# Casting half of the MLP weight pieces from DRAM to DRAM, later first stores, and gated rows turned on TensorE, in a hybrid decoder block

## The chip, the cores and the metric

The kernel runs on the 8 cores of one Trainium2 chip. Each core takes one sequence of the batch (8192 rows of 1024) and computes all of it; nothing passes between cores. The metric is the device time of the slowest core, in microseconds. A profile is of one execution, on the slowest core.

## The reference

`x` is (8, 8192, 1024) float32. One layer does, per sequence:

```python
h    = rms_norm(x, norm1_g)
cols = h @ w_in                                   # 1024 x 4864
o_a  = hgrn2_branch(q, f, i, g)                   # gated linear recurrence, chunks,
                                                  # per-head norm, times silu(g)  -> 512
o_b  = swa_sink_attention(q, k, v)                # window 128, 8 heads, 2 kv heads -> 512
mixed = sigmoid(gate_a) * (o_a @ w_branch_a) + sigmoid(gate_b) * (o_b @ w_branch_b)
x    = x + mixed @ w_out
h2   = rms_norm(x, norm2_g)
u    = h2 @ w_up                                  # 1024 x 5632: gate, val
x    = x + (gelu(conv3(gate)) * val) @ w_down     # 2816 x 1024
```

## The kernel before

**Tiles and stages.** A sequence is cut into 16 tiles `t` of 512 rows, each in 4 blocks `b` of 128. Each tile goes through an attention stage (input products, recurrence, window attention, branch products, `w_out`) and an MLP stage (22 up pieces, 12 down pieces). The order in time is: attention of tiles 0 and 1 together, MLP of tile 0 with attention of tile 2, MLP of tile 1 with attention of tile 3, and so on.

**Weights.** The weights lie in DRAM as float32 in `wall`, cut into 61 pieces of 128 x 2048: 27 of attention (`a_names`) and 34 of the MLP (`f_names`: `up` 0 to 21, then `dn` 0 to 11). They do not stay in the core. A ring `wA` of 5 slots holds attention pieces, a ring `wF` of 5 slots holds MLP pieces (and 5 of the first attention pieces), and 3 slots `ef` hold the pieces `wo` 1 to 3 once. The first time a piece is needed POOL issues a DMA `wA<-wall` or `wF<-wall`, which casts to bf16 on the way (software queue, q0). SP then stores the bf16 copy from the slot to the DRAM scratch `wscr` (`wscr<-wA`, `wscr<-wF`), and all later tiles load the bf16 copy with `wA<-wscr` or `wF<-wscr` (hardware queue, q1). A slot is free for the next piece when its last product is done and, where it is stored, its store has landed. For the MLP, `kept_at` says when the store is made: pieces 0 to 17 are stored in tile 0, pieces 18 to 33 in tile 1. So pieces 18 to 33 are cast from `wall` twice: 34 loads from `wall` for tile 0, 16 more for tile 1.

**Order.** Each engine runs a list of steps written at build time. Every stream (a Python generator such as `sp_wF`, `pool_wF`, `pe_hg`) yields steps with a priority; a rehearsal with an own cost model lays them out in time, and the order it finds is then played as plain instructions, in order, on each engine (PE, ACT, DVE, POOL, and SP, which only issues DMAs). A `wait_ge` becomes a real wait of the engine's queue; a `not_before` shapes the order in the rehearsal and issues nothing (L118). An instruction that waits holds all that stand behind it on its engine.

**Gated rows.** In the recurrence the output of each block (`o`, bf16, in a `ba` buffer) has rows on the partitions, and the branch product needs columns there. `sp_oT` turns it with a DMA transpose into `gs` (for tile 1, `gs` lies in the `x1` buffers, so that the trace calls it `x`: `gs<-ba` and `x<-ba`). The branch products of tile `t` wait for all 4 blocks. Other turns in the first tiles (rows of `x`, keys `kt`) are done by TensorE with the identity `ident`, and copied from PSUM by ACT (L1346 and the copy `kt<-bank`).

**Start.** ACT issues the constants in the order `cft` (372 floats per partition), `cbt` (identity and scan mask), `gB[0]` (the norm's gain, 512 KB). Warm-up products on TensorE (L1027) need `cbt`. `sp_wAstore` may store the attention pieces from the moment that tile 1's rows `xn` have landed. All matrix products go through the helper `mm` (L694 to L697), the down products through L1704, ACT's operations through L121, DVE's and POOL's through L124 to L139, DMAs through L145.

## Time and profile before

| | us |
|---|---|
| median of 3 runs | 3701.06 |
| lowest, highest of the 3 | 3593.55, 4153.96 |
| the profiled execution, its own time | 3593.04 |
| span of its slowest core (core 2) | 3591.5 |
| spans of the 8 cores | 3567.4 to 3591.5 |
| PE busy on core 2 | 3518.5 (98% of the span) |
| DVE, ACT, POOL busy | 2239.3, 1917.7, 716.5 |

The profiled execution is 0.5 us under the lowest of the three runs; their median is 3.0% above it. Busy shares are of the span. The matrix products are pipelined, so the duration of one matmul (about 379 ns) is longer than its share of a busy engine.

### The profile page before, as it was taken

What the parts mean: (1) busy time and instruction counts of PE and PEld (TensorE: products, weight loads), DVE (VectorE), ACT (ScalarE), POOL (GpSimd) and SP (SyncE); (2) the same over time, 40 slices, a digit from 0 to 9 for tenths busy, and PEclk for the clock granted to TensorE, in tenths of its full rate; (3) what the DMA queues carried; (4) which work ended last, traced back from release to release, by engine and by line L of the source; (5) the groups of instructions that cost most, each with busy time, mean ns of one, the idle gap of its engine ahead of it and who ended that gap; (6) DMA issues with size and microseconds to landing.
All of it is one profiled execution on the core that took longest, in us unless ns stands there. A gap on an engine that the chain in (4) does not pass through costs nothing.

```text
span 3591.5 us, 61416 instructions; the slowest of 8 cores (3567.4 to 3591.5 us)
## 1 busy us (share of the span) xinstructions
PE 3518.5 (98%) x18102; PEld 1630.6 (45%) x18102; DVE 2239.3 (62%) x3769; ACT 1917.7 (53%) x2755; POOL 716.5 (20%) x1286
## 2 busy tenths in 40 slices
PE   7989999999999999999999999999999999999999
PEld 3434444444444444444444444444444444444444
DVE  5677456475766657666675766657667575666633
ACT  6646454463835547464563835547464464745521
POOL 2332202221122211212121122211212121122100
PEclk9989999999999999999999999999999999999999
DMA  9879979967787777877867787777777777777474
GB/s 218 168 208 238 161 198 246 261 205 212 205 237 207 218 216 211 226 209 230 219 210 204 220 238 207 209 209 217 227 205 241 207 215 212 219 226 219 166 214 147
DMA packets 412545, 763.64 MB, mean 213 GB/s; under 512 B 232512, under 2 KB 232896, under 8 KB 412224
## 3 DMA queue, kind: packets, MB, share of 16 engines
q1 hardware_dynamic: 400704, 719.51, 68.6%
q0 software_dynamic: 11088, 39.33, 7.7%
q8 instruction: 158, 2.59, 0.3%
q14 instruction: 163, 1.34, 0.2%
q10 hardware_dynamic: 432, 0.88, 0.1%
HBM read 633.24 MB, written 114.29 MB: 208 GB/s over the span
## 4 chain that ended last, share of the span: by engine, by line
PE 89%; DMA 7%; DVE 1%; issue 1%; SPq 1%; POOL 1%; ACT 0%; DVEq 0%; ACTq 0%; POOLq 0%
PE bank L696 70%; PE bank L1704 15%; DMA wscr<-wF 1%; DMA wF<-wall 1%; DMA wF<-wscr 1%; DMA xt<-x 1%; PE bank L1492 1%; SPq L145 1%; PE bank L1479 1%; DMA h2scr<-xs 1%; DMA x<-ba 0%; PE bank L1356 0%; PE bank L1366 0%; PE bank L1497 0%; PE bank L1367 0%
## 5 line engine op out<-in xcount | busy, mean ns | idle before, releaser
L696 PE MATMUL bank<-h2T,wF 128*128 128x512 bf16 x5632 | 1294.4, 379 | 8.5 <-DMA wF<-wscr 5.5
L696 PEld LDWEIGHTS bank<-h2T,wF 128*128 128x128 bf16 x5632 | 541.7, 98 | 669.2 <-issue 42.3
L696 PE MATMUL bank<-hT,wA 128*128 128x512 bf16 x2880 | 678.4, 380 | 7.8 <-ACT kt L121 3.2
L1704 PE MATMUL bank<-wF,act 128*128 128x512 bf16 x2816 | 651.4, 380 | 6.4 <-DMA wF<-wall 6.4
L130 DVE SCALAR_TENSOR_TENSOR ef<-bank,cft,ef 128x512 f32<-128x512 f32 x704 | 527.4, 749 | 110.9 <-ACT ef L121 72.2
L121 ACT ACT_TABLE_LOAD x395 | 506.8, 1283 | 111.5 <-PE bank L696 48.1
L121 ACT ACTIVATE ef<-bank,cft 128x512 f32<-128x512 f32 x352 | 272.9, 775 | 495.5 <-PE bank L696 472.4
L696 PEld LDWEIGHTS bank<-hT,wA 128*128 128x128 bf16 x2880 | 277.5, 98 | 343.0 <-issue 24.9
L1704 PEld LDWEIGHTS bank<-wF,act 128*128 128x128 bf16 x2816 | 274.4, 98 | 334.4 <-issue 10.7
L696 PE MATMUL bank<-wA,hT 128*128 128x512 bf16 (+1 forms) x2272 | 379.4, 317 | 4.6 <-DMA wF<-wall 4.1
L121 ACT ACTIVATE fa<-bank 128x512 f32<-128x512 f32 x336 | 198.0, 594 | 274.1 <-PE bank L696 252.7
L127 DVE TENSOR_TENSOR act<-ef,bank 128x512 bf16<-128x512 f32 x352 | 240.6, 684 | 163.9 <-PE bank L696 161.1
L696 PEld LDWEIGHTS bank<-wA,hT 128*128 128x128 bf16 x2272 | 187.1, 98 | 175.4 <-issue 8.1
L127 DVE TENSOR_TENSOR x<-bank,x 128x512 f32<-128x512 f32 x128 | 81.3, 686 | 288.0 <-PE bank L1704 288.0
L121 ACT ACTIVATE fa<-fa 128x512 f32<-128x512 f32 x320 | 201.2, 629 | 95.1 <-DVE gsum L127 79.2
L127 POOL TENSOR_TENSOR qst<-qst,mhalf 128x8 f32<-128x8 f32 x80 | 141.6, 1776 | 538.4 <-DVE qst L124 538.1
L121 ACT ACTIVATE xs<-xt 128x1024 bf16<-128x1024 f32 x128 | 134.5, 1055 | 194.0 <-DVE xt L130 159.2
L121 ACT ACTIVATE ef<-ef 128x512 f32<-128x512 f32 x352 | 219.7, 624 | 26.9 <-DVE ef L130 24.1
L139 POOL COPY ef<-halo 128x2 f32<-128x2 f32 x352 | 93.8, 266 | 628.6 <-DVE act L127 623.2
L696 PE MATMUL bank<-wA,mixT 128*128 128x512 bf16 x912 | 213.7, 380 | 0.0
L130 DVE SCALAR_TENSOR_TENSOR xs<-xt,nst,gB 128x1024 bf16<-128x1024 f32 x128 | 183.9, 1437 | 43.6 <-POOL nst L127 41.0
L139 POOL COPY halo<-ef 128x2 f32<-128x2 f32 x352 | 65.8, 187 | 568.1 <-DVE ef L130 567.7
(134 smaller groups left out, 3244.2 us busy)
## 6 DMA issues: line engine op xcount, KB each, us to landing
wF<-wscr SPq DMA_DIRECT2D x466, 512.0 KB, 4.8
wA<-wscr SPq DMA_DIRECT2D x378, 512.0 KB, 6.2
xt<-x SPq DMA_DIRECT2D x128, 512.0 KB, 7.4
x1scr<-xt SPq DMA_DIRECT2D x64, 512.0 KB, 3.0
x<-x1scr SPq DMA_DIRECT2D x64, 512.0 KB, 9.5
y<-x SPq DMA_DIRECT2D x64, 512.0 KB, 11.7
wF<-wall POOLq DMA_DIRECT2D x51, 512.0 KB, 11.6
wscr<-wF SPq DMA_DIRECT2D x37, 512.0 KB, 12.2
```

The costliest lines, as they stand in the source:

```text
L121: return self.h.activation(**kw)
L127: return self.h.tensor_tensor(**kw)
L130: return self.h.scalar_tensor_tensor(**kw)
L139: return self.h.tensor_copy(**kw)
L145: return self.h.dma_start(**kw)
L696: inst = h.matmul(bank, lhsT=lhsT(k), rhs=rhs(k), start=k == 0, stop=k == n - 1)
L1479: inst = h.matmul(cols(bank.ap), lhsT=kn[hs(kv), b + kb, :], rhs=A.qn[hs(kv), :, sl(b)], start=True, stop=True)
L1492: h.matmul(num[hs(kv)], lhsT=vt[:, b + kb, hs(kv)], rhs=BA.get("ep", t, b, kb, kv).ap, start=kb == keys_of(t, b)[0], stop=kb == 1)
L1704: inst = h.matmul(bank.ap, lhsT=act[:, c, sl(b)], rhs=w[:, c % 4 * 512:c % 4 * 512 + 512], start=c == 0, stop=c == NFC - 1)
```

## The change

It does four things.

1. `AWAY`: the MLP pieces 6, 8, ..., 32 (14 pieces) are no longer loaded by POOL into a slot. The new stream `pool_cast` casts them from `wall` straight to `wscr`, DRAM to DRAM, on the software queue; SP's `sp_wF` loads them from `wscr` in tile 0 already. In the rehearsal the casts come after the last attention piece (`CAST_FROM` 26) and one after the other (`DEEP` 1); in the program a cast waits for the cast four before it, and SP's load waits for its cast.
2. `kept_at` goes: the other 20 MLP pieces are cast once and stored in tile 0. In tile 1 all 34 come from `wscr`.
3. `sp_wAstore` is put, in the rehearsal, behind the landing of the attention piece `akv` (the seventh) instead of behind tile 1's rows.
4. The gated rows of tiles 0 and 1 (`PE_GS` 2) are turned by TensorE (`pe_oT`: 4 transposes into one bank) and copied by ACT (`act_oT`). At the start ACT first loads the identity alone (`idt`, 32 KB), then `gB[0]`, then `cft`, then the scan mask; the warm-up is 96 products of 128 columns where it was 26 of 512.

```diff
+CAST_FROM = 26
+AWAY = tuple(range(6, 34, 2))
+PE_GS = 2
...
+        def gs_ready(t, b):
+            return a_oT.at(t, b) if t < PE_GS else (s_oT[b], 16 * (t - PE_GS + 1))
...
-        kept_at = {n: 1 if n in f_names and f_names.index(n) >= 18 else 0 for n in pidx}
+        away = [f_names[i] for i in AWAY]
+        s_cast = [sem(f"cast_dma{i}") for i in range(4)]
...
         def stored(name):
-            t = kept_at[name]
-            return (home(t, name) if name in a_names else WF).get(t, name).done(1)
+            if name in away:
+                i = away.index(name)
+                return s_cast[i % 4], 16 * (i // 4 + 1)
+            return (home(0, name) if name in a_names else WF).get(0, name).done(1)
...
         # sp_wAstore
-                h.not_before(*XT.get("xn", 1, 3).done())
+                h.not_before(*w_att(0, "akv", 0).done())
...
         def sp_oT(h):
-            for t in range(ntile):
+            for t in range(PE_GS, ntile):
...
         def sp_wF(h):
-            for t in range(1, ntile):
+            for t in range(ntile):
                 for i, name in enumerate(f_names):
-                    if t <= kept_at[name]:
+                    if t == 0 and name not in away:
                         continue
...
         # sp_wFstore, and pool_wF in the same way: tile 0 alone, without the pieces away
+            for i, name in enumerate(f_names):
+                if name in away:
+                    continue
...
+        def pool_cast(h):
+            for i, name in enumerate(away):
+                yield 0, 0.9
+                n = piece_size(name)
+                h.not_before(*w_att(0, *a_names[min(CAST_FROM + i, len(a_names) - 1)]).done())
+                if i >= DEEP:
+                    h.not_before(s_cast[(i - DEEP) % 4], 16 * ((i - DEEP) // 4 + 1))
+                if i >= 4:
+                    h.wait_ge(s_cast[i % 4], 16 * (i // 4))
+                h.dma_start(out=wscr[pidx[name], :, 0:n], in_=wall[pidx[name], :, 0:n]).then_inc(s_cast[i % 4], 16)
...
         def act_set(h):
             yield -1, 0.0
+            h.dma_start(out=idt[:], in_=cb_d[:, 0:128]).then_inc(c_id, 16)
+            h.dma_start(out=gB[0][:], in_=c_g[0]).then_inc(c_g0, 16)
             h.dma_start(out=cft[:], in_=cf_d).then_inc(c_cf, 16)
-            h.dma_start(out=cbt[:], in_=cb_d).then_inc(c_cb, 16)
-            h.dma_start(out=gB[0][:], in_=c_g[0]).then_inc(c_g0, 16)
+            h.dma_start(out=cbt[:], in_=cb_d[:, 128:CBN]).then_inc(c_cb, 16)
...
-                        for _ in range((14, 6, 3, 3)[b]):
-                            h.matmul(bank.ap, lhsT=ident, rhs=cbt[:, 128:640], start=True, stop=True)
+                        for _ in range((56, 16, 12, 12)[b]):
+                            h.matmul(bank[:, 0:128], lhsT=ident, rhs=ident, start=True, stop=True)
...
+        def pe_oT(h):
+            for t in range(PE_GS):
+                for b in range(NB):
+                    yield t, 0.45 + 0.09 * b
+                    st = BA.get("o", t, b)
+                    bank = PS.take(("oT", t, b), a_oT.at(t, b), keep=1, kind="A", most=6)
...
+                    h.wait_ge(*d_hgn.at(t, b, "o"))
+                    flat = bank.ap.bitcast(BF16)
+                    for hd in HD:
+                        inst = h.transpose(out=flat[:, sl(hd)], in_=st[:, sl(hd)], identity=ident)
+                    inst.then_inc(*p_oT.up(t, b))
+
+        def act_oT(h):
...
+                    h.wait_ge(*p_oT.at(t, b))
+                    h.activation(out=att(t).gs[:, b, :], in_=PS.get("oT", t, b).ap.bitcast(BF16)[:, 0:512], func=AF.Copy).then_inc(*a_oT.up(t, b))
```

## Rows read from the trace of the kernel before

**Rows 1.** Busy time by stretch: PE, PEld, DVE, ACT, POOL, granted clock, DMA share, GB/s.

```profile
0.00:21.00 21.00, 10.03 (x51) 4.50 (x52) 7.52 (x22) 9.30 (x17) 9.13 (x25) 1.00 0.88 214
21.00:60.00 39.00, 30.47 (x188) 15.52 (x189) 21.77 (x37) 24.60 (x39) 7.73 (x7) 0.91 1.02 230
60.00:211.00 151.00, 139.96 (x824) 67.20 (x823) 104.83 (x205) 104.33 (x166) 52.65 (x55) 0.98 0.83 180
211.00:228.00 17.00, 6.76 (x46) 3.38 (x44) 10.79 (x18) 9.87 (x16) 5.33 (x8) 0.66 0.97 163
228.00:292.00 64.00, 62.88 (x313) 28.03 (x312) 45.49 (x72) 29.89 (x48) 15.42 (x21) 0.96 0.74 247
292.00:455.00 163.00, 153.32 (x815) 72.07 (x813) 86.80 (x147) 81.86 (x118) 41.29 (x84) 0.99 1.06 192
455.00:640.00 185.00, 177.12 (x858) 79.71 (x858) 114.02 (x182) 99.07 (x141) 33.32 (x76) 0.99 0.82 221
...
800.00:3400.00 2600.00, 2600.00 (x13328) 1205.52 (x13327) 1671.87 (x2808) 1428.87 (x2020) 503.53 (x892) 1.00 0.75 216
```

**Rows 2.** PE's waits, 292 to 455 us: who waited for whom, total, times, longest.

```profile
PE bank L1704 <- DMA wF<-wall: 4.9, 2, 3.9
PE bank L696 <- DMA wF<-wall: 2.1, 2, 2.0
```

**Rows 3.** Chain of work that ended last, 0 to 500 us: start, us, what.

```profile
1.99 10.84 DMA gB<-c_g
...
20.89 18.96 DMA xt<-x
...
211.36 16.05 DMA x<-ba
...
442.71 18.14 DMA xt<-x
```

**Rows 4.** DMA queues, 0 to 21 us: packets, MB, share of 16 engines' time.

```profile
q10 hardware_dynamic: 432, 0.88, 15.6%
```

**Rows 5.** DMA queues, 228 to 292 us (no software queue in it).

```profile
q1 hardware_dynamic: 4625, 15.73, 73.0%
```

**Rows 6.** DMA queues and issues, 292 to 455 us; issues: count, KB, median us to landing.

```profile
q0 software_dynamic: 3796, 13.57, 63.3%
...
wscr<-wF SPq DMA_DIRECT2D x13, 512.0 KB, 12.2
```

**Rows 7.** PE in order of time, 140 to 262 us: start, us, instructions, wait before them.

```profile
144.34 0.38 PE L1346 MATMUL bank<-cbt,x 128*128 128x128 bf16 x4 [0.27 <-DVE S L127]
147.94 2.66 PE L696 MATMUL bank<-hT,wA 128*128 128x512 bf16 x6 [3.21 <-ACT kt L121]
...
227.55 1.87 PE L696 MATMUL bank<-x,wA 128*128 128x512 bf16 x4 [6.92 <-DMA x<-ba]
...
230.92 1.91 PE L696 MATMUL bank<-ef,mixT 128*128 128x512 bf16 x4
...
237.45 1.03 PE L696 MATMUL bank<-wA,mixT 128*128 128x512 bf16 x4
...
249.04 13.11 PE L696 MATMUL bank<-x,wA 128*128 128x512 bf16 x60 [0.18 <-DVE x L127]
```

**Rows 8.** ACT in order of time, 140 to 150 us.

```profile
144.56 1.28 ACT L121 ACT_TABLE_LOAD   x1
...
147.11 0.58 ACT L121 ACTIVATE kt<-bank 128x512 bf16<-128x512 bf16 x1
```

**Rows 9.** POOL in order of time, 110 to 500 us.

```profile
211.14 1.60 POOL L145 DMA_DIRECT2D ef<-wall  x3
...
292.74 0.61 POOL L145 DMA_DIRECT2D wF<-wall  x1 [3.50 <-PE bank L696]
```

**Rows 10.** SP in order of time, 0 to 300 us.

```profile
21.31 10.77 SPq L145 DMA_DIRECT2D wscr<-wA  x4
```

**Rows 11.** DMA issues of the whole span: count, KB, median us to landing.

```profile
x1scr<-xt SPq DMA_DIRECT2D x64, 512.0 KB, 3.0
...
ef<-wall POOLq DMA_DIRECT2D x3, 512.0 KB, 12.3
```

More of the change, by code:

```diff
@@ L558, in build_program @@
         cft = sb("cft", [128, CFN], F32)
-        cbt = sb("cbt", [128, CBN], BF16)
+        idt = sb("idt", [128, 128], BF16)
+        cbt = sb("cbt", [128, T], BF16)
         mask_st = sb("mask_st", [128, 128], F32)
@@ L795, in sp_oT @@
                     h.wait_ge(*d_hgn.at(t, b, "o"))
-                    h.dma_start(out=cols(att(t).gs[:, b, :]), in_=BA.get("o", t, b).ap, transpose=True).then_inc(s_oT[int(t == 1)][b], 16)
+                    h.dma_start(out=cols(att(t).gs[:, b, :]), in_=BA.get("o", t, b).ap, transpose=True).then_inc(s_oT[b], 16)
         def sp_xr(h, tiles):
@@ L852, in sp_wF @@
                     n = piece_size(name)
-                    w = WF.take((t, name), last_mlp(t, name), dmas=("hw",), after=(t, f_names[i - 1]) if i else (t - 1, f_names[-1]))
+                    w = WF.take((t, name), last_mlp(t, name), dmas=("hw",), after=(t, f_names[i - 1]) if i else (t - 1, f_names[-1]) if t else (0, a_names[9]))
                     for s, v in w.free:
@@ L859, in sp_wFstore @@
         def sp_wFstore(h):
[L860 to L868 removed]
+            for i, name in enumerate(f_names):
+                if name in away:
+                    continue
+                yield 0, i / len(f_names)
+                n = piece_size(name)
+                w = WF.get(0, name)
+                h.wait_ge(*w.done())
+                h.dma_start(out=wscr[pidx[name], :, 0:n], in_=w[:, 0:n]).then_inc(*w.inc(1))
         def sp_x1F(h):
@@ L907, in pool_wF @@
         def pool_wF(h):
-            for t in range(2):
-                for i, name in enumerate(f_names):
-                    if kept_at[name] < t:
-                        continue
-                    yield t, i / len(f_names)
-                    n = piece_size(name)
-                    store = kept_at[name] == t
-                    w = WF.take((t, name), last_mlp(t, name), *([1] if store else []), dmas=("sw", "hw") if store else ("sw",), after=(t, f_names[i - 1]) if i else (t - 1, f_names[-1]) if t else (0, a_names[9]))
-                    for s, v in w.free:
-                        h.wait_ge(s, v)
-                    if t == 0:
-                        h.not_before(*WA.get(0, ("gab", 0)).done())
-                    h.dma_start(out=w[:, 0:n], in_=wall[pidx[name], :, 0:n]).then_inc(*w.inc())
+            for i, name in enumerate(f_names):
+                if name in away:
+                    continue
+                yield 0, i / len(f_names)
+                n = piece_size(name)
+                w = WF.take((0, name), last_mlp(0, name), 1, dmas=("sw", "hw"), after=(0, f_names[i - 1]) if i else (0, a_names[9]))
+                for s, v in w.free:
+                    h.wait_ge(s, v)
+                h.not_before(*WA.get(0, ("gab", 0)).done())
+                h.dma_start(out=w[:, 0:n], in_=wall[pidx[name], :, 0:n]).then_inc(*w.inc())
@@ L1428, in dve_hgn @@
                     yield t, 0.42 + 0.09 * b
-                    st = BA.take(("o", t, b), turned(s_oT, t, b))
+                    st = BA.take(("o", t, b), p_oT.at(t, b) if t < PE_GS else gs_ready(t, b))
                     for s, v in st.free:
```

40 lines of the change are left out of this document (19 added, 21 removed).

## The prediction, made before the changed kernel was run

> **What bounds the kernel now.** I read first the busy times. PE is busy 3518.5 us of a span of 3591.5 us, so only 73.0 us could go by filling gaps. The table by stretch [rows 1] says where they are: from 800 to 3400 us PE has no gap, with the DMA engines at 0.75 of their time. That stretch is PE work that the change does not touch. Up to 640 us the gaps are 11.0 + 8.5 + 11.0 + 10.2 + 1.1 + 9.7 + 7.9 = 59.4 us; the other 13.6 us lie behind 640 us, nearly all at the end, which the change leaves alone. To the gaps comes the clock: from 21 to 60 us and from 211 to 228 us the granted clock is 0.91 and 0.66.
>
> Then I read what ends the gaps. From 21 to 60 us the chain [rows 3] hangs 18.96 us on one load of rows, beside DMA engines at 1.02. From 211 us it hangs 16.05 us on the transpose `x<-ba`, the last block of tile 1's gated rows; PE idles 6.9 us right before its products and 10.2 us in the stretch, and after it four matmuls take 1.87 to 1.91 us where they take 1.03 at full clock: a clock near 1.2 instead of 2.4 GHz, after an idle PE [rows 7]. In tile 0's MLP, 292 to 455 us, the DMA engines stand at 1.06, and 7.0 of PE's 9.7 idle us wait for a cast load of a weight piece [rows 1, 2]. Behind it tile 3's rows take 18.14 us to land [rows 3].
>
> **What a piece costs the DMA engines.** From 292 to 455 us the software queue moved 13.57 MB, 25.9 pieces of 0.524 MB, in 63.3% of 163 us = 103.2 us: **3.98 us of all 16 engines for a load with cast** [rows 6]. From 228 to 292 us only plain transfers ran (the software queue has no row): 73.0% of 64 us for 15.73 MB, which is **1.56 us for 0.524 MB without a cast** [rows 5].
>
> **The casts and stores.** Before: 34 + 16 = 50 loads with cast, 34 stores, 18 loads from the scratch for tile 1. After: 20 loads with cast, 14 casts DRAM to DRAM, 20 stores, 14 + 34 = 48 plain loads. The trace has no cast DRAM to DRAM. Its low bound is a load with cast, 3.98; its high bound is that plus a plain transfer for the write, 5.54. I take 3.98, since it reads and writes the same bytes in the same packets as the load. In all: -16 x 3.98 - 14 x 1.56 + 30 x 1.56 = -38.7 us of engine time, but unequally spread:
>
> - 228 to 292 us: POOL issues nothing to the software queue between `wo` 3 (211 us) and the sixth MLP piece (292.7 us) [rows 9], and the engines are at 0.74, so 0.26 x 64 = 16.6 us are free: room for 4 of the 14 casts.
> - 292 to 455 us: 15 loads with cast where there were 29, the 10 other casts, 14 plain loads more, 15 stores for 13. -14 x 3.98 + 10 x 3.98 + 14 x 1.56 + 2 x 1.56 = +9.0 us, in a stretch that is full.
> - from 455 us (tile 1's MLP): 16 x 3.98 = 63.7 us less; 16 stores go and 16 plain loads come.
>
> What is PE time of this? In tile 0's MLP +9.0 us of transfers speak against, the slots for: a stored piece holds its slot for the load and then 12.2 us for its store [rows 6], a piece away gives it back after its last product. At most the 9.7 us of gap go. I take **-2** (-9 to +31; the upper end is the 9.0 plus 14 x 1.56 of the dear cast, every us of it paid by PE). In tile 1's MLP, 7.9 us of gap, among them that of the late rows: **-4** (-8 to 0). POOL issues 50 + 0 of these DMAs before and 34 after; its 14 waits on the cast four before stand ahead of the norms' small powers and the halo copies, but four casts are 15.9 us of engine time and the next comes later than that. SP gets 14 loads more in tile 0's MLP; each waits for a slot and for its cast, and holds the `wA` loads, rows and transposes behind it. While the casts run ahead that costs nothing; if not, see the third rival.
>
> The Trainium skill (DMA: Bandwidth & Descriptors, Anatomy of one DMA) says that most of a DMA's fixed cost is the receipt of the last write, and that this can be surprisingly long when it goes to HBM. It would speak against casts that land in DRAM; but stores to DRAM on quiet engines land here in 3.0 us by the median [rows 11], so this trace does not show it. The same page (Bandwidth) gives about 358 GB/s per core when both cores of a pair stream; 1.05 MB read and 0.52 MB written through that would be an estimated 4.4 us per cast. By that the full stretch would get 15 us instead of 9.
>
> **Late first stores.** Four or five stores (5 x 1.56 = 7.8 us of engines) leave the time from 21.3 us on [rows 10], where PE idles 8.5 us and waits on transfers; they come back after about 40 us, before the slots are wanted. **-4** (-8.5, all of the gap, to +3, if they hit the stretch to 211 us, whose gaps are 11.0 us). Half of the 7.8, as half of that stretch is already idle PE by latency and not by rate.
>
> **Start.** ACT's queue moves 0.88 MB in 15.6% of 21 us = 3.3 us [rows 4]. `cft` and `cbt` (346 KB of it) go behind `gB`, the identity's 32 KB before it: 314 KB, 1.2 us earlier. The chain starts with `gB`, which lands at 12.8 us [rows 3]. POOL gets `cft` later but waits then for rows anyhow. **-1.2** (-3 to 0). The warm-up keeps its columns within 8%: nothing.
>
> **Gated rows on TensorE.** Away goes the wait of 16.05 us at 211 us. Its place takes 4 transposes, 0.38 us, and a copy by ACT, 0.58 us [rows 7, 8]. What is late next are the pieces `wo` 1 to 3: issued at 211 us, landing after 12.3 us [rows 9, 11], so at 223.5 us, four us before the old end. In between PE can do tile 1's branch products, 60 matmuls in 13.1 us that ran at 249 us [rows 7], if the new order has them there. At most 10.2 us of gap and 3 us of slow clock go (12 matmuls at 1.87 to 1.91 per four, each four stepping about 0.8 later than at 1.03); at least 4. I take **-9**. Against it 8 x 0.38 = **+3** us of transposes on PE, and 8 copies on ACT, which has time; but its queue can be behind: the same turn of keys cost PE 3.2 us once, since ACT stood in a table load and two activations [rows 7, 8]. That twice more is the bad end. Together **-6** (-13 to +5). The 8 transposes also leave SP and the full DMA engines; I count nothing for it.
>
> **Sum.** -1.2 - 4 - 6 - 2 - 4 = -17.2 us. Against the profiled execution's 3593.0 us that is **3576 us**. That execution lies 0.5 us under the lowest of the runs shown and 3.0% under their median of 3701; the forecast is to be held against it and the lowest.
>
> **The rivals.**
>
> *The cast is dear and fills tile 0's MLP (slower).* A cast reads and writes DRAM and costs 5.54 us, so that the full stretch gets 9.0 + 14 x 1.56 = 31 us of transfers and PE pays them. The rest stays: 3593 - 15 + 31 = **3609**. For it: 1.06 of share already, 7 us of waits on these loads. Against: faster slots, and casts that may run in the 0.83 before 211 us. It decides from the point where the stretch costs over 15.2 us, a cast of 4.4 us. Chance 0.17. The page's estimate lies at that point, and with it the time would be 3593.
>
> *The gaps move only.* The products at 211 us wait for `wo`, the stores come back among the key and query transposes, ACT's copies are late; terms of start and tile 1's MLP alone remain: 3593 - 5 = **3588**. For it: these pieces land only 4 us before. Chance 0.2.
>
> *The casts are not where they should be.* What puts them into the idle stretch is a hint in the rehearsal, no wait. If POOL comes to them at 290 us or later, the 4 casts for the free 16.6 us go into the full stretch, SP's loads wait for them, and all behind these waits: 3593 - 15 + 9 + 17 = **3604**. Chance 0.1.
>
> *Everything gives.* PE's gaps in 21 to 60, 211 to 228, 292 to 455 and 455 to 640 us all but go: -3 - 8 - 12 - 8 - 8 = **3554**. Chance 0.13.
>
> The forecast itself has 0.4.
>
> **Range and chances.** The bounds of the terms add to -42 and +39; they won't all fall together. From 3548, under the last rival, to 3630, over the dear cast and a bad turn of ACT; that leaves out 2 in 10. About 2% (72 us) is what a measurement of this kernel can tell from no change; that would take all gaps of the kernel, or twice the dear cast. Faster by over 2%: 0.03, slower: 0.05, within: 0.92.
>
> **What would show it.** From 211 to 228 us no wait on a DMA transpose, PE busy over 14 of 17 us, a clock near 1: the gated rows are right. Casts between 215 and 290 us, a share near 1 there, and landings of 4 to 8 us each: the cast's price. Waits of PE on `wF` pieces from 292 to 455 us under 7 us: the slots win; over 20 us: the dear cast. SP's waits on casts: the third rival. Landing of the rows behind 442 us in under 12 us: tile 1's term. Wrong is the prediction if PE has gaps or other counts after 800 us, or if the first 640 us hold as much gap as before.

## The result, and the profile after

Over 20 runs each, the changed kernel took 3612.23 us by the median and the kernel before 3604.36. The ratio of undisturbed runs, which leaves out those that a die with a lower clock drew out, is **1.0038, 95% interval 1.0027 to 1.0050**: slower by 0.4%, some 13.8 us. Under the bound of 2% that is no change; it is still a loss of well over its uncertainty, where 17 us of gain were forecast. The profiled execution took 3613.2 us, 20 us over the 3593.0 of before. It lies in the range, 37 us from the forecast, and close to the first rival's 3609; whether for that rival's reason is the first question.

Busy time of the changed kernel by stretch, on its slowest core; columns as in [rows 1]:

```profile
0.00:21.00 21.00, 7.59 (x77) 7.48 (x78) 4.69 (x18) 6.26 (x12) 5.50 (x19) 0.85 0.57 151
21.00:60.00 39.00, 29.95 (x213) 16.35 (x214) 19.18 (x33) 22.66 (x39) 6.01 (x11) 0.95 1.02 202
60.00:211.00 151.00, 138.77 (x852) 69.25 (x866) 103.94 (x202) 107.97 (x178) 56.05 (x57) 0.99 0.98 200
211.00:228.00 17.00, 13.79 (x63) 5.69 (x64) 15.90 (x31) 7.41 (x12) 6.20 (x8) 0.90 0.75 223
228.00:292.00 64.00, 54.51 (x277) 25.35 (x280) 40.79 (x63) 24.53 (x44) 19.70 (x30) 0.89 0.83 180
292.00:455.00 163.00, 130.74 (x652) 60.58 (x663) 86.77 (x143) 87.49 (x121) 32.75 (x72) 0.91 1.04 206
455.00:640.00 185.00, 179.53 (x902) 83.56 (x919) 101.67 (x166) 83.63 (x127) 26.17 (x66) 1.00 0.79 224
```

Against [rows 1]: 211 to 228 us went from 6.76 to 13.79 busy at a clock of 0.90 where it was 0.66, as the change wants it. Then 228 to 292 loses 8.4 us, and **292 to 455 loses 22.6 us** and clock, 0.91 for 0.99. What PE waited for there, in the waits view of 228 to 455 us (total, times, longest), and when, in PE's order of time:

```profile
PE bank L706 <- DMA wF<-wscr: 31.4, 3, 14.2
PE bank L1695 <- DVE xs L134: 4.1, 2, 3.1
```

```profile
310.01 1.89 PE L706 MATMUL bank<-h2T,wF 128*128 128x512 bf16 x8
326.07 6.62 PE L706 MATMUL bank<-h2T,wF 128*128 128x512 bf16 x24 [14.17 <-DMA wF<-wscr]
...
380.06 3.47 PE L706 MATMUL bank<-h2T,wF 128*128 128x512 bf16 x8 [4.09 <-DMA wF<-wscr]
...
408.77 1.86 PE L706 MATMUL bank<-h2T,wF 128*128 128x512 bf16 x4 [13.15 <-DMA wF<-wscr]
```

These are the new loads of the pieces cast ahead; before, PE's waits for MLP pieces from 228 to 455 us came to 7.0 us, all for casting loads [rows 2]. The clock's part is in these rows too: eight matmuls took 1.89 us before the wait, and behind the one of 14 us the next 24 took 6.62 us, 2.2 us for eight; behind the third wait four took 1.86, as four did in [rows 7] at the level of 1.2 GHz. The chain of waits has the load that the first of these waits was for, issued at 294.82 us, with 31.12 us until it landed, and the one of the third with 25.68:

```profile
294.82 31.12 DMA wF<-wscr
...
382.96 25.68 DMA wF<-wscr
```

To lay the kernels side by side I added up two things over all eight cores: idle PE, and what the clock kept back (length of the stretch times one minus the granted clock). Means per core, us, idle + clock:

| kernel | 0–120 | 120–200 | 200–280 | 280–480 | 480–800 | sum |
|---|---|---|---|---|---|---|
| before | 25.1+4.8 | 6.1+4.4 | 12.7+8.0 | 7.0+1.8 | 5.6+0.8 | 76.3 |
| after | 24.8+7.1 | 4.7+1.8 | 12.2+9.4 | **24.7+12.5** | 4.6+0.0 | 101.8 |
| casts_alone | 26.4+5.1 | 6.1+4.8 | 13.2+7.8 | 23.1+8.5 | 1.9+0.0 | 96.9 |
| no_casts | 25.2+6.0 | 6.2+4.0 | 12.2+8.0 | 12.9+4.0 | 9.9+5.2 | 93.6 |
| casts_an_eighth | 24.3+5.0 | 6.2+4.0 | 13.2+8.4 | 5.0+2.5 | 2.4+0.0 | 70.9 |
| load_on_software_queue | 24.8+4.8 | 6.2+4.0 | 13.6+8.0 | 27.8+11.8 | 4.6+3.6 | 109.1 |
| cast_and_load | 25.6+6.2 | 6.1+3.8 | 13.5+8.2 | 32.1+13.0 | 10.1+4.4 | 123.0 |
| casts_seven | 26.2+5.7 | 6.1+4.4 | 13.5+8.2 | 21.9+9.0 | 3.4+0.0 | 98.3 |
| casts_early | 24.2+4.8 | 18.6+7.9 | 15.7+10.2 | 9.0+4.8 | 3.6+0.0 | 98.7 |
| rows4k | 24.2+6.3 | 4.5+2.6 | 12.3+9.0 | 26.0+14.0 | 4.4+0.4 | 103.6 |
| gated_alone | 24.3+4.2 | 5.1+1.9 | 16.6+12.8 | 7.0+2.0 | 8.9+3.6 | 86.6 |
| gated_ordered | 25.1+3.6 | 4.5+1.9 | 19.3+13.1 | 10.6+4.0 | 8.0+2.8 | 92.9 |
| gated_tile0_only | 25.4+4.7 | 5.1+1.2 | 14.8+12.2 | 4.0+0.8 | 6.6+3.2 | 77.9 |
| late_stores_alone | 22.6+5.1 | 11.1+4.7 | 13.7+6.6 | 7.1+2.0 | 8.2+4.0 | 85.2 |
| cft_first_same_order | 21.5+5.7 | 5.3+2.2 | 12.1+8.8 | 29.7+15.0 | 4.2+0.0 | 104.5 |
| order_control_a | 21.1+3.0 | 13.5+6.1 | 9.1+8.9 | 5.6+0.8 | 7.4+2.4 | 77.9 |
| order_control_b | 25.7+5.4 | 5.4+3.4 | 13.4+8.6 | 5.2+0.8 | 7.8+2.8 | 78.5 |

Each line is one execution and a mean of cores, while the time is the slowest core's, so sums and timed ratios differ by up to 12 us; the table says *where*, the ratios *how much*. For the changed kernel it says that all of the loss, 28.4 us, is in 280 to 480 us, with 2.9 us net taken back elsewhere. From 800 to 3400 us PE is busy 2596.0 us per core before and 2595.8 after (2600.0 on six cores of each; on the other two some 2% of the matmul records are missing from the trace, among them core 6, whose rows stand above): the change does not reach there.

### The profile page after: what moved, and what is told of

It reads as the page before. It is cut to its first block, busy times and chain, and to the rows that moved or that the text cites. A ratio compares the mean times of both kernels' runs of the same rounds, so it can differ in the third digit from the quotient of the medians.

```text
span 3611.6 us, 61226 instructions; the slowest of 8 cores (3579.6 to 3611.6 us)
## 1 busy us (share of the span) xinstructions
PE 3495.4 (97%) x17849; PEld 1639.1 (45%) x18204; DVE 2237.7 (62%) x3769; ACT 1910.0 (53%) x2756; POOL 704.5 (20%) x1270
## 4 chain that ended last, share of the span: by engine, by line
PE 90%; DMA 4%; issue 2%; DVE 1%; SPq 1%; ACT 1%; POOL 0%; DVEq 0%; ACTq 0%; POOLq 0%
PE bank L706 70%; PE bank L1744 17%; DMA wF<-wscr 3%; SPq L149 1%; PE bank L1532 1%; PE bank L1519 1%; DMA xt<-x 1%; DMA y<-x 1%; DVE ef L134 1%; PE bank L1374 0%; PE bank L1384 0%; PE bank L1537 0%; PE bank L1385 0%; DMA cft<-cf 0%; PE bank L1354 0%
## 5 line engine op out<-in xcount | busy, mean ns | idle before, releaser
L706 PEld LDWEIGHTS bank<-h2T,wF 128*128 128x128 bf16 x5632 | 542.8, 98 | 702.6 <-issue 78.5
L706 PE MATMUL bank<-hT,wA 128*128 128x512 bf16 x2817 | 669.5, 379 | 12.0 <-DMA wA<-wall 4.4
L1744 PE MATMUL bank<-wF,act 128*128 128x512 bf16 x2768 | 644.0, 379 | 2.5
L706 PEld LDWEIGHTS bank<-hT,wA 128*128 128x128 bf16 x2880 | 276.8, 98 | 340.7 <-issue 21.9
L125 ACT ACTIVATE ef<-ef 128x512 f32<-128x512 f32 x352 | 219.8, 625 | 25.4 <-DVE ef L134 22.6
```

The source lines that it names most:

```text
L125: return self.h.activation(**kw)
L706: inst = h.matmul(bank, lhsT=lhsT(k), rhs=rhs(k), start=k == 0, stop=k == n - 1)
L1744: inst = h.matmul(bank.ap, lhsT=act[:, c, sl(b)], rhs=w[:, c % 4 * 512:c % 4 * 512 + 512], start=c == 0, stop=c == NFC - 1)
```

## The experiments

**The casts, with all MLP stores in tile 0, and nothing else.** `casts_alone` is the kernel before with the parts of the diff on `away`, `s_cast`, `stored`, `sp_wF`, `sp_wFstore`, `pool_wF` and `pool_cast`:

```diff
+AWAY = tuple(range(6, 34, 2))
...
-                    if t <= kept_at[name]:
+                    if t == 0 and name not in away:
...
+        def pool_cast(h):
```

> The kernel before with the first and second part of the change alone: 14 MLP pieces cast DRAM to DRAM (as 16 packets of 32 KB each), all others cast once and stored in tile 0; start, first stores and gated rows as before. Theory A (casts cost by their packets): the loss is here, ratio 1.002 to 1.006, with PE waiting over 20 us for wF<-wscr before 800 us. Rival (the loss is from the start and from the new order of PE around 240 us): ratio 0.998 to 1.001.

Measured: 1.0029 [1.0018, 1.0040]. This part alone has three quarters of the loss, and its line in the table has the 280 to 480 us of the whole change: 23.1 idle there for 24.7. The wait of over 20 us on `wF<-wscr` that the theory named did not come, it is 7.4. Instead PE waits once for 14.5 us, until 332.64 us, for a `wA` piece of tile 2's attention. That is a load which the change does not touch; it shares SP's queue with the new loads and the 16 DMA engines with the casts:

```profile
PE bank L702 <- DMA wA<-wscr: 14.5, 1, 14.5
...
PE bank L702 <- DMA wF<-wscr: 7.4, 1, 7.4
```

**No piece cast ahead, all 34 stored in tile 0.**

```diff
-AWAY = tuple(range(6, 34, 2))
+AWAY = ()
```

> The kernel before with all 34 MLP pieces cast once by the load and stored in tile 0 (no piece is cast DRAM to DRAM, none twice). It takes 16 casting loads out of tile 1 and puts 16 stores into tile 0's MLP; the software queue stays silent from 228 to 292 us. Theory D (the casts' traffic beside the hardware queue makes the loss of casts_alone, 1.0029): landings of x1scr<-xt and wA<-wscr there stay at 4 to 8 us as before, ratio 0.998 to 1.001. Rival (the stage of tile 0's MLP is short of slots and engine time whatever brings the copy): 16 stores of 1.56 us and their slots cost 5 to 20 us, ratio 1.001 to 1.006, with PE's waits in 292 to 455 us.

Measured: 1.0022 [0.9990, 1.0054], which doesn't part it from the kernel before or from `casts_alone` by time. The landings stay short, as the theory said: from 228 to 310 us `x1scr<-xt` takes 3.0 us, `wA<-wscr` 6.6 and `h2scr<-xs` 3.4 by the median. All the same the table has 16.9 us in 280 to 480 us where the kernel before has 8.8. Its profile loses in other places, 6.2 us in one wait for a casting load of an MLP piece, and behind 440 us 3.6 and 3.4 us for DVE. That these come from slots held for the stores of all 34 pieces was not tested.

**Same casts, same order, an eighth of the bytes.** Of the casts only the first eighth of each row moves, and the 14 pieces' loads read another piece (`f` 0 of the attention) at their own size. `Live` is the pass that writes the program; the rehearsal still sees the full casts, so that order and counts of instructions stay.

```diff
+                    src = pidx[name]
+                    if isinstance(h, Live) and name in away:
+                        src = pidx[("f", 0)]
...
+                if isinstance(h, Live):
+                    n //= 8
                 h.dma_start(out=wscr[pidx[name], :, 0:n], in_=wall[pidx[name], :, 0:n]).then_inc(s_cast[i % 4], 16)
```

> casts_alone, the same instructions in the same order, but each DRAM to DRAM cast moves only an eighth of its columns, and the loads of these 14 pieces read another piece of the scratch (part of the MLP's weights is left out, so the output is another). Only the casts' bytes go, from 14 x 3.9 to about 14 x 0.5 us of engine time. Theory D2 (the casts' traffic beside the hardware queue): PE's wait of 14.5 us on wA<-wscr goes, x1scr<-xt lands after under 7 us again (16.7 with full casts), PE's idle from 320 to 360 us falls from 8.9 to under 3 us, ratio to the kernel before 0.997 to 1.0005. Rival (the planned order, or 14 loads more on SP's queue, make the loss): ratio 1.002 to 1.004, wait still over 8 us.

Measured: **0.9956 [0.9941, 0.9971]**, the only gain of the study above 0.2%, with part of the work left out, and more than its theory gave it. The casts' bytes (seven eighths of them) so cost 1.0029 - 0.9956 = 0.0073 of 3600 us = **26 us** (the two intervals leave some 7 us to either side), and without them this part would gain 16. That the loads gain by not having to wait for their casts is out: SP waits in `casts_alone` for no cast up to 700 us, nor in the changed kernel. The queues and landings of 228 to 310 us show how. Before:

```profile
q1 hardware_dynamic: 4896, 16.76, 60.8%
q0 software_dynamic: 528, 1.97, 15.2%
...
x1scr<-xt SPq DMA_DIRECT2D x8, 512.0 KB, 4.1
wA<-wscr SPq DMA_DIRECT2D x7, 512.0 KB, 7.6
...
h2scr<-xs SPq DMA_DIRECT2D x4, 256.0 KB, 4.4
```

casts_alone:

```profile
q1 hardware_dynamic: 4079, 13.51, 55.3%
q0 software_dynamic: 516, 4.34, 39.0%
...
x1scr<-xt SPq DMA_DIRECT2D x8, 512.0 KB, 16.7
...
wA<-wscr SPq DMA_DIRECT2D x6, 512.0 KB, 22.9
...
h2scr<-xs SPq DMA_DIRECT2D x4, 256.0 KB, 35.5
```

casts_an_eighth:

```profile
q1 hardware_dynamic: 5190, 17.05, 65.1%
q0 software_dynamic: 1261, 1.84, 15.7%
...
x1scr<-xt SPq DMA_DIRECT2D x8, 512.0 KB, 5.6
wA<-wscr SPq DMA_DIRECT2D x7, 512.0 KB, 8.4
...
h2scr<-xs SPq DMA_DIRECT2D x4, 256.0 KB, 6.5
```

In these 82 us the two queues took 76.0% of the engines before and 94.3% with the casts. The hardware queue moved 13.51 MB where it moves 17.05 in the same order with an eighth of the casts' bytes, and the transfers shown landed 3 to 8 times later than before (the rows `xt<-x` 1.7 times, 12.0 us for 6.9). Six casts went out in this time. At some 3.9 us of engine time each (worked out below) they asked for 23.6 us, and 24% of 82 us, 19.7, were free before. So the engines were filled by more than what was free, and the transfers of the hardware queue paid with their landings. No run put only as many full casts there as the free time holds.

**Why the bytes cost that: the size of their packets?** The trace has a cast DRAM to DRAM as 16 packets of 32 KB, one per engine. The Trainium skill (DMA: Bandwidth & Descriptors, Queues, rings and completion order) says that an engine goes round its queues packet by packet, draining a whole one before it turns to the next. By that, long packets could hold the hardware queue's small ones up. The changed kernel with rows of the scratch that don't lie end to end has its casts in short rows:

```diff
-    wscr = nc.dram_tensor("wscr", [npiece, 128, 2048], BF16, kind="Internal").ap()
+    wscr = nc.dram_tensor("wscr", [npiece, 128, 2176], BF16, kind="Internal").ap()
```

> The changed kernel with one edit: the rows of the DRAM scratch are 2176 bf16 apart instead of 2048, so that a cast DRAM to DRAM can no longer be laid as 16 runs of 16384 elements and goes as 128 rows of 2048. The order of all instructions is the same as in the changed kernel. Theory A (the packets): a cast of 16 packets of 32 KB holds each DMA engine for 4.2 us and leaves all of them standing for about 3 us behind it, 14 times, so that the hardware queue's loads land after 25 to 31 us and PE waits 33.9 us for wF<-wscr. Then packets of 4 KB take 10 to 20 us off the changed kernel's 13.8 us of loss: ratio to the kernel before 0.998 to 1.001, PE's waits on wF<-wscr before 800 us under 15 us. Theory B (the sum of traffic in a full stretch, my second rival of the prediction turned round): the packets' size does not matter; ratio 1.003 to 1.005 as before the edit, waits near 34 us. Theory C (equal turns per packet): a 4 KB packet of the software queue takes 0.32 us and one of the hardware queue 0.16 us, they take turns, so more small packets of casts slow the hardware queue more: ratio 1.004 to 1.008.

Measured: 1.0040 [1.0027, 1.0053]. From 215 to 292 us `x1scr<-xt` lands after 16.6 us (19.6 in the changed kernel), the software queue moved the same 3.67 MB there as 1008 packets instead of 230, and PE waits from 228 to 455 us as it did without the edit:

```profile
PE bank L706 <- DMA wF<-wscr: 28.9, 3, 14.6
```

The packets' size falls as a cause; the rule itself is neither shown nor refuted.

**Or the queue of the 14 new loads?** The casts as in `casts_alone`, but the loads of the 14 pieces in tile 0 issued by POOL on the software queue:

```diff
-            for t in range(ntile):
+            for t in range(1, ntile):
...
+                cast = name in away
...
+                if cast:
+                    h.wait_ge(*stored(name))
+                h.dma_start(out=w[:, 0:n], in_=(wscr if cast else wall)[pidx[name], :, 0:n]).then_inc(*w.inc())
```

> casts_alone with one edit: in tile 0 the 14 pieces away are loaded from the scratch by POOL on the software queue and not by SP on the hardware queue. The bytes are the same. Theory D1 (the moved loads stand in line behind the hardware queue's backlog of rows and attention weights; the cast loads they replace had a queue of their own): PE's waits on wF pieces before 500 us fall under 4 us and the ratio to 0.998 to 1.001. Theory D2 (the casts' traffic itself slows every transfer of the hardware queue from 228 us on, so that the wait of 14.5 us on wA<-wscr stays): ratio 1.002 to 1.004, landings of x1scr<-xt still over 12 us.

Measured: 1.0075 [1.0048, 1.0101], slower than either theory allowed. From 228 to 310 us `x1scr<-xt` lands after 16.1 us and `wA<-wscr` after 30.2, with a wait of PE of 17.5. Taking the loads off the hardware queue does not relieve it. That agrees with the Trainium skill (DMA: Bandwidth & Descriptors, Issuing engines are not separate DMA queues): transfers of all issuing engines end on the same 16 DMA engines.

**Casts on top, nothing saved.** As the last one, but the loads in tile 0 come from the weights with a cast, so that the 14 casts are pure addition until tile 1:

```diff
-                if cast:
-                    h.wait_ge(*stored(name))
-                h.dma_start(out=w[:, 0:n], in_=(wscr if cast else wall)[pidx[name], :, 0:n]).then_inc(*w.inc())
+                h.dma_start(out=w[:, 0:n], in_=wall[pidx[name], :, 0:n]).then_inc(*w.inc())
```

> casts_alone with one edit: in tile 0 the 14 pieces are loaded and cast from wall by POOL as before the change, without a store, and the DRAM to DRAM casts come on top, for tile 1 alone. Against load_on_software_queue each of these loads costs about 2.4 us of engine time more (3.98 for 1.56), 34 us in all in tile 0's MLP. Theory D2 or any theory of engine time: slower than both, ratio 1.004 to 1.010. Theory D1 (only the queue counts): ratio 0.999 to 1.002.

Measured: 1.0096 [1.0072, 1.0121], 32.1 us idle in 280 to 480 us and one wait for `wA<-wscr` of 21.3. The loss is clearly larger than that of `casts_alone`, which has less traffic; from the run before it the time doesn't part it, as the intervals overlap.

**Fewer casts.**

```diff
-AWAY = tuple(range(6, 34, 2))
+AWAY = tuple(range(8, 34, 4))
```

> casts_alone with 7 casts instead of 14 (pieces 8, 12, ..., 32); the other 27 pieces are stored in tile 0. If the loss goes with the casts' bytes, half of them cost half of 26 us, but 7 stores of 1.56 us more enter tile 0's MLP: ratio 0.999 to 1.0015, landings of x1scr<-xt under 10 us. If stores are as dear as casts (no_casts gave 1.0022, 0.999 to 1.0054): 1.0015 to 1.003, that is no better than either end.

Measured: 1.0028 [1.0016, 1.0040], the loss of all 14. Six of the seven still go out between 228 and 310 us, as many as in `casts_alone`; the landings there (15.9, 29.4 and 40.5 us for `x1scr`, `wA`, `h2scr`) and the wait for `wA<-wscr` (17.7 us) stay. That points to how many casts meet this burst and not to how many there are; the 7 stores more of this run speak for the loss as well, and it doesn't part the two.

**Earlier casts.** They start behind the tenth attention piece, in the time before 211 us where the engines are at 0.83 [rows 1]:

```diff
-CAST_FROM = 26
+CAST_FROM = 10
```

> casts_alone with one edit: in the rehearsal cast i stands behind the landing of attention piece 10 + i instead of the last one, so that 5 or 6 of the 14 casts are issued from about 80 to 210 us (DMA engines at 0.83 there in the kernel before). casts_an_eighth showed that the casts' bytes cost 26 us (1.0029 against 0.9956). Theory (a place with free engine time makes them cheaper): idle of PE from 320 to 360 us falls from 8.9 to under 5 us, ratio 0.998 to 1.002. Rival (there the cast traffic slows the query, key and gated transposes and the attention pieces, on which PE waits as well): idle from 80 to 240 us rises by over 5 us from 22.4, ratio 1.003 to 1.008.

Measured: 1.0053 [1.0032, 1.0074]. The idle time of 280 to 480 us shrinks from 23.1 to 9.0, and that of 120 to 200 us grows from 6.1 to 18.6: PE waits there once for 19.8 us for the turned keys from ACT. The loss moved with the casts. The way from the casts to the keys can be read from its trace: from 80 to 200 us the transposing DMAs on SP's queue land late, and ACT, which must copy the keys, stands 24.1 us in one wait for a transpose `gs<-ba`. Before, in 80 to 200 us:

```profile
x<-ba SPq DMA_TRANSPOSE x6, 3.8
gs<-ba SPq DMA_TRANSPOSE x4, 6.5
```

casts_early, the same time, and ACT's waits from 120 to 200 us:

```profile
x<-ba SPq DMA_TRANSPOSE x5, 27.1
gs<-ba SPq DMA_TRANSPOSE x4, 14.8
...
ACT ba L124 <- DMA gs<-ba: 24.1, 1, 24.1
```

So the rival's account, that the transposes are slowed, holds.

**Gated rows alone.** The kernel before with `PE_GS = 2` and its functions:

```diff
+PE_GS = 2
...
-            for t in range(ntile):
+            for t in range(PE_GS, ntile):
...
+        def pe_oT(h):
```

> The kernel before with the gated rows of tiles 0 and 1 turned by TensorE and copied by ACT, nothing else of the change. My term for this part was -6 us (-13 to +5). The mean idle time of PE over the 8 cores in 40-us slices fell from 4.6 + 3.6 (80 to 160 us) and 11.9 (200 to 240 us) to 1.8 + 0.6 and 4.9 in the changed kernel, and rose from 0.8 to 7.3 us from 240 to 280 us. Theory (the gain is real and the rise is from the casts' traffic): ratio 0.996 to 0.999, PE idle from 240 to 280 us under 3 us. Rival (given back at once, since PE's new order puts short products that wait for DVE ahead of tile 1's branch products): ratio 0.999 to 1.001 and idle of 5 us or more from 240 to 280 us.

Measured: 1.0036 [1.0021, 1.0052]. The wait at 211 us is gone, 3.5 us are won from 120 to 200, and 8.7 are lost from 200 to 280, 6.1 behind 480 (there is a wait of 5.5 us for `wA<-wscr` at 630 to 690 us). PE from 239 to 255 us, idle time in brackets:

```profile
239.00 0.38 PE L1683 MATMUL bank<-cbt,xs 128*128 128x128 bf16 x4 [1.67 <-DVE xs L131]
...
242.35 1.01 PE L1683 MATMUL bank<-cbt,xs 128*128 128x128 bf16 x8 [2.14 <-DVE nst L125]
...
246.84 0.64 PE L1520 MATMUL bank<-ba,vt 128*64 128x512 bf16 x2 [1.32 <-ACT ba L122]
248.06 0.64 PE L1520 MATMUL bank<-ba,vt 128*64 128x512 bf16 x2 [0.59 <-ACT ba L122]
249.68 0.64 PE L1525 MATMUL bank<-ba,ones 128*64 128x512 bf16 x2 [0.98 <-DVE ba L128]
...
254.39 6.73 PE L702 MATMUL bank<-h2T,wF 128*128 128x512 bf16 x24 [2.13 <-ACT h2T L122]
```

The products that had stood behind the transpose (the first four of tile 1's branch products and tile 0's `w_out`) are done by 234 us, and what is left to PE hangs link by link on DVE and ACT: tile 0's second norm and its turns, and tile 1's window attention. In the kernel before PE idles 0.8 us from 240 to 280 us.

**Its order mended.** The rehearsal is told to keep the turns of tile 0's MLP rows behind tile 1's branch products:

```diff
-                        if t:
-                            h.not_before(*p_upv.at(t - 1, NFC - 1))
+                        h.not_before(*(p_upv.at(t - 1, NFC - 1) if t else Y.p_br.at(1, 5, 1)))
```

> gated_alone with one hint more for the rehearsal: the turned rows of tile 0's second norm stand behind the sixth branch product of tile 1 on PE (so that PE's order from 230 to 290 us is that of the kernel before). gated_alone gave 1.0036, with PE idle 6.9 us from 200 to 240 us (11.9 before) and 9.7 us from 240 to 280 us (0.8 before). Theory F (the gain at 211 us is real and the new order gave it back): idle from 240 to 280 us under 3 us, ratio 0.997 to 0.9995. Rival (ready rows of the output and DVE are the limit there whatever the order): idle from 240 to 280 us stays over 6 us or moves behind it, ratio 1.001 to 1.004.

Measured: 1.0029 [1.0018, 1.0040]; 19.3 us idle in 200 to 280, more than unmended. The products then wait for `x`, the window attention's output, until 258.54 us, 9.5 later than in [rows 7]. My theory, that the new order had merely put the branch products too late, falls.

**Only tile 0's gated rows.**

```diff
-PE_GS = 2
+PE_GS = 1
```

> The kernel before, with TensorE turning only tile 0's gated rows; tile 1's go by transposing DMAs as before. Idle PE per 40 us, mean of eight cores: before 3.6 us in 120-160, 11.9 in 200-240, 0.8 in 240-280; with both tiles turned on TensorE 0.6, 6.9, 9.7. Theory: the 9 us at 240-280 come from tile 1's turn alone, since it lets PE run ahead of tile 1's window attention on DVE and ACT. Then here 120-160 stays near 0.6, 200-240 is back at 11 to 12, 240-280 is under 3, and the ratio is 0.998 to 1.000. Rival: four copies more on ACT and a new order are enough, whichever tile; then 240-280 holds 8 us or more and the ratio is 1.003 or above. Second rival: tile 0's turn brings nothing at 120-160 by itself; then that slice is 3 to 4 and the ratio 1.000.

Measured: 1.0009 [0.9995, 1.0023]. That tile 1's turn alone makes the gap falls as well: with tile 1's rows still by DMA the slice from 240 to 280 us has 8.5 us idle (0.8 before, 9.7 with both tiles). The planned order has changed with it. The transposes no longer end last: the wait at 218 to 224 us is now for a `wo` piece, 5.99 us, which the prediction named as what is late next. Then the same chain comes out:

```profile
224.07 3.23 PE L702 MATMUL bank<-ef,mixT 128*128 128x512 bf16 x8 [5.99 <-DMA ef<-wall]
...
246.18 0.61 PE L1683 MATMUL bank<-cbt,xs 128*128 128x128 bf16 x8 [1.41 <-DVE nst L125]
...
255.32 0.59 PE L1683 MATMUL bank<-cbt,xs 128*128 128x128 bf16 x4 [2.96 <-DVE xs L131]
```

This supports neither tile: three orders in which PE is through with tile 0's attention earlier all wait again before tile 0's MLP. That the chain of norm and window attention has a length of its own, which no gain on PE shortens, fits all three; an experiment that shortens it on DVE or ACT was not made. The idle time is not the gated rows' own either: `late_stores_alone` has 7.6 us from 240 to 280 us and `order_control_b`, which changes no step, 6.4, with less of it before 240 us.

**Late first stores alone.**

```diff
-                h.not_before(*XT.get("xn", 1, 3).done())
+                h.not_before(*w_att(0, "akv", 0).done())
```

> The kernel before with the first stores behind the landing of akv and nothing else of the change. My term was -4 us (-8.5 to +3). Theory (four stores leave the stretch from 21 us on, in which PE waits on transfers): PE's idle from 0 to 80 us falls by 2 to 5 us from 20.5, ratio 0.998 to 0.9995. Rival (the stretch is bound by the cast loads' own queue, so nothing is gained, and the stores come back among the transposes at 60 to 80 us): ratio 0.9995 to 1.002.

Measured: 1.0015 [0.9999, 1.0031]. The start gains 2.2 us to 120 us, half of the term; from 120 to 200 us 5.3 are lost, where the longest wait, new with this order, is for DVE:

```profile
PE bank L1497 <- DVE ba L127: 7.2, 1, 7.2
```

**The start.** In the changed kernel POOL stands on `cft`, which now comes behind `gB`, and the first weight load goes out at 17.33 us, where it went at 9.13:

```profile
9.13 0.76 POOL L145 DMA_DIRECT2D wA<-wall  x1 [2.05 <-DMA xt<-x]
...
13.61 0.34 POOL L143 COPY halo<-cft 128x22 f32<-128x22 f32 x2 [11.81 <-DMA cft<-cf]
17.33 1.82 POOL L149 DMA_DIRECT2D wA<-wall  x3
```

The changed kernel with `cft` ahead of `gB`, once with the order planned anew, once with this and `rows4k` together, once in the program alone with the order kept:

```diff
+            h.dma_start(out=cft[:], in_=cf_d).then_inc(c_cf, 16)
             h.dma_start(out=gB[0][:], in_=c_g[0]).then_inc(c_g0, 16)
-            h.dma_start(out=cft[:], in_=cf_d).then_inc(c_cf, 16)
```

> The changed kernel with one edit: ACT issues cft ahead of gB instead of behind it (the identity stays first, the scan mask last). Theory A (start): POOL stood 11.8 us at its copy of the halo, which needs cft, and the first weight load was issued at 17.3 us instead of 9.1 us; that costs 5 us of the 13.8. Then the first load is issued at 9 to 11 us, the first product of hT comes at 22 to 24 us instead of 27.6, and the ratio to the kernel before is 1.001 to 1.003. Rival: the start is made up by 60 us, since DMA engines are the limit from 21 us on; ratio 1.0035 to 1.005.

> Both edits of the two runs before, in the changed kernel. If both theories A hold, they add: 15 to 25 us off the changed kernel, ratio to the kernel before 0.994 to 0.999, below 1 beyond its interval. If only the packets matter 0.998 to 1.001; if neither, 1.003 to 1.005.

> The changed kernel with cft issued ahead of gB, as in cft_first, but with the order of all other instructions as the changed kernel has it (the rehearsal does not see the swap). cft_first gave 1.0081, which went against the theory of the start. Theory A (late cft costs 3 to 6 us at the start; cft_first was slower through the new order that the rehearsal then laid out): first load from wall issued at 9 to 12 us, ratio 1.0020 to 1.0035, under the changed kernel's 1.0038 by 2 to 6 us. Rival (the start is no loss, later waits take it back): ratio 1.0035 to 1.005.

Measured: 1.0081 [1.0060, 1.0102], 1.0080 [1.0063, 1.0097] and 1.0035 [1.0022, 1.0048]. The first differs from the last in the order alone, and that order is worth 0.0046 of loss (17.8 us idle in 160 to 240 us where the changed kernel has 9.0); it says nothing of `cft`. With the order kept, the first weight load goes out at 12.69 us and idle PE to 120 us falls from 24.8 to 21.5, but 280 to 480 us rises from 24.7 to 29.7: it seems that PE arrives earlier at transfers that are no earlier. The start is mended, and the time (1.0035 for 1.0038) does not show it.

**Is any new order a loss?** The kernel before, with only the planner's assumed landing time changed:

```diff
-    LAND_NS = 2600.0
+    LAND_NS = 2800.0
```

(and 2400.0 in the second)

> A control: the kernel before, with no step changed; only the rehearsal's constant for a transfer's landing is 2800 ns instead of 2600, which lays some of the same instructions in another order. It tells how much of a loss can come from a new order alone. Theory G (the kernel before has an order that happened to fit, and most other orders lose): ratio 1.001 to 1.005 and PE's idle from 160 to 280 us at other places than before (2.6, 11.9, 0.8 us). Rival (orders laid by the same rules are alike): 0.999 to 1.001.

> The same control with 2400 ns. Here the new order puts turned rows of the norms ahead of tile 1's branch products on PE, as in the changed kernel. Theory G: ratio 1.001 to 1.005, with idle of over 5 us from 240 to 280 us. Rival: 0.999 to 1.001.

Measured: 0.9982 [0.9965, 0.9998] and 0.9995 [0.9966, 1.0024]. A mere new order moves a stretch by up to 9 us and the time by 0.2% in these two; it does not always lose. But two are few, and `cft_first` against `cft_first_same_order` is a third pair that differs in order alone, by 0.0046. So not only the 0.0015 of the late stores and the 0.0009 of tile 0's rows, the 0.0036 of `gated_alone` too can be the order's and not the part's. That the parts measured alone, 0.0029 + 0.0036 + 0.0015, add to twice the 0.0038 of the whole fits this. The cost of the casts' bytes does not hang on it: its two runs have the same order.

No version that computes the whole thing beats the kernel before by more than the 0.2% of `order_control_a`, which is none of the change.

## Why the prediction was wrong, step by step

**What bounds the kernel**: held. PE from 800 to 3400 us is untouched, and the differences read here are gaps and clock before 800. Two counts in it are off and enter no sum: 3.1 of the 13.6 us placed "nearly all at the end" lie between 640 and 800 us, and 10 of the 14 casts wait for the one four before, not 14.

**The price of a cast**, 3.98 us taken, 5.54 as the other end: held, though not for the reason given, as a cast went not "in the same packets as the load" but in 16 of 32 KB. From 215 to 292 us the changed kernel's software queue moved seven casts' bytes, 3.67 MB, and nothing else,

```profile
q0 software_dynamic: 230, 3.67, 35.8%
```

27.6 us of 77, **3.94 us per cast** (3.5 on core 4 of the same execution, 31.9% for the same bytes). So the first rival is not what happened. Its condition, a cast of 4.4 us or more, was not met; that its time, 3609, nearly was is luck, and its sign, over 20 us of waits on `wF` pieces (31.4), came because it put the loss in the right stretch with a wrong cause. The sign could not tell the two apart. The estimate of 4.4 from the Trainium skill's rate (DMA: Bandwidth & Descriptors, Bandwidth) was 0.5 too high, and its long receipt of a write to DRAM doesn't show in the price.

**"228 to 292 us: ... 16.6 us are free: room for 4 of the 14 casts"** is the step that failed, and with it the term of -2 for tile 0's MLP. It has two faults. Nothing in the kernel keeps the casts there to four. From 220 to 292 us eight were issued, and from 228 to 292 us the changed kernel's software queue took

```profile
q0 software_dynamic: 192, 3.15, 38.2%
```

which is 24.4 us of engine time for the 16.6 that were free. And the landings of the other transfers had no price in it. This stretch carries the burst of the hardware queue on which tile 0's MLP and tile 2's attention start, and its landings went from 4 to 8 us to 17 to 35 (`casts_alone`; 21 to 33 in the changed kernel from 228 to 292 us). Measured, the term is 17.7 us idle + 10.7 of clock = **+28** in the changed kernel (table, 280 to 480 us), just inside its upper bound of +31. The casts' bytes account for about as much: 26 us by the ratio of the runs, 24 in this column of the table. The sum counted +9.0 us of transfers against the term, the right way, and let the slots outweigh it. Without most of the bytes 280 to 480 us has 5.0 us idle for 7.0; whether that gain is the slots' or that of fewer casting loads was not parted. The text named "landings of 4 to 8 us each" as the sign; those of the casts took 11.3 us (228 to 310 us), and the other transfers' landings, which mattered, were not on my list. This term had no price for the clock either: behind the waits of 14.2 and 13.2 us the matmuls ran at the lower level for a time, 10.7 us here.

**Tile 1's MLP**, -4 taken: 480 to 800 us has 1.8 us less idle and clock, 4.5 in `casts_alone`, so the direction held and the size was half. The sign held too: the rows issued at 442 us before, which took 19.6 us to land by the median, are issued at 525 us in the changed kernel and land after 8.5 us; in `casts_alone`, issued from 435 us on, after 12.2. That the gain comes from them was not tested.

**Gated rows on TensorE**, -6 taken. The wait of 16.05 us went, and 211 to 228 us got 13.8 us busy and a clock of 0.90, nearly what was named. The step "in between PE can do tile 1's branch products ... if the new order has them there" failed, and the row it cites could have said so: in [rows 7] the 60 matmuls start behind 0.18 us of wait for `x`, tile 1's window attention, and not behind the transposes. They were ready only then. Closing a gap ahead of them brings nothing unless that chain ends sooner, and it ended later, at 254.69 us in the changed kernel and 258.54 in `gated_ordered`, for 249.04. Within the whole change 120 to 280 us has 3.1 us less idle and clock, half of the forecast; alone, with the order that came with it, the kernel is slower by 0.36%. ACT's copies were not late; the bad end that I had priced did not come.

**Late first stores**, -4 taken: -2.2 at the start, alone, and no gain in time (1.0015). **Start**, -1.2 taken: the changed kernel has 2.0 us more to 120 us. "POOL gets `cft` later but waits then for rows anyhow" failed: POOL's first weight loads stand behind its halo copy from `cft`, and went from 9.13 to 17.33 us. I had looked at who reads the table and not at what is queued behind the reader.

Summed by the table: +2.0 to 120 us, -3.1 to 280, +28.4 to 480, -1.8 to 800, +25.5 against -17.2. Of this error of 42.7 us, 30.4 is the one term whose bounds reached from -9 to +31 and of which I took a value near the favourable end. The prediction's own sign of being wrong came: by the rows above, the first 640 us hold 85.1 us of gaps where they held 59.4.

**The other rivals.** The gaps moved, as the second says, but for its 3588 the casts would have had to be free. The casts were where they should be, from 220.18 us on, and SP waited for none of them, so the third is out.

**Open**: by what mechanism the hardware queue's landings grow so much beside the software queue (neither packet size nor the queue of the loads); whether four full casts or fewer in 228 to 292 us would have been free; which link before tile 0's MLP sets the 254 to 258 us; and what of the losses of the other parts is the order's.

## To carry to other kernels

A mean DMA share of 0.75 does not say that a quarter of the engines can be had at no cost: where a burst is on the way that PE waits for soon after, its landing times are the resource. Here they went up 3 to 8 times at a mean share of 0.94. Count how many added transfers can really meet in the stretch, put a price on them by what lands during it, and measure it by shrinking the bytes with the order kept, which separates them from the reshuffled plan. Before a wait is removed, look at the small wait in front of the work meant to fill the gap: its releaser is what is late next. Controls that change the order and nothing else say how large a loss an edit to a planned kernel must show before it means anything; take several, since three pairs here gave 0.05%, 0.2% and 0.46%.

## What the runs showed of the hardware beyond what was expected

A cast from DRAM to DRAM costs the 16 engines about as much as a casting load to the chip (3.98 us): 3.5 to 3.9 us for 1.05 MB read and 0.52 MB written, so the write to DRAM adds nothing visible. With rows end to end it ran as 16 packets of 32 KB; `rows4k` with short rows gave the same kernel time. With 4.3 MB of software-queue traffic in 82 us, at 94% of the engines, the median landing of 0.26 MB stores on the hardware queue was 35.5 us; with 1.8 MB in the same order it was 6.5, and 4.4 before. And PE's waits cost more than themselves: with 31.4 us of waits on `wF<-wscr`, 292 to 455 us ran at a mean granted clock of 0.91 where it had 0.99, 13 us of clock beside the 22.6 of lost busy time.
